# Values kept with a block of ones beside each head, so that one 128-column product gives sums and denominators in both attentions

## What was changed

Values of the prompt (`V_p`), of the latent tokens (`V_sa`, `V_sb`) and of the cache (`cv`) are stored as 192 columns for each pair of heads: head 0, a block of 64 ones, head 1. Columns 0 to 127 are then [head 0, ones] and columns 64 to 191 [ones, head 1]; one matmul of 128 columns gives sums in one half of the partitions and denominators in the other half, the halves swapped between the heads. The ones are written by GpSimd. The denominators must change partitions: ScalarE does it, with the Ln cut in two in the prompt attention, and with two copies in the latent attention, behind which VectorE takes the reciprocal in place. The multiplies are cut by head. Some buffers move for the larger values, and a cache load becomes two DMAs.

```diff
-        V_p = sb("V_p", O_ACT + 16384, (8, 1024))
+        V_p = sb("V_p", O_ACT + 16384, (8, 8, 192))
-        V_s = sb("V_s", O_ACT + 30720, (7, 1024))
+        V_sa = sb("V_sa", O_ACT + 32768, (4, 8, 192))
+        V_sb = sb("V_sb", O_WD, (3, 8, 192))
-        cv = ring("cv", [sb("cv0", O_SB + 3072, (4, 128)), sb("cv1", O_XSH + 8192, (4, 128))])
+        cv = ring("cv", [sb("cv0", O_SB + 3072, (4, 192)), sb("cv1", O_WD + 9216, (4, 192))])
...
+        def v_s(tc):
+            return V_sa[:, tc] if tc < 4 else V_sb[:, tc - 4]
+        def v_columns(v):
+            return v.rearrange("p a (t n) -> p a t n", t=3)[:, :, 0:3:2]
+        def of_heads(b):
+            return b.rearrange("p (a t n) -> p a t n", a=2, t=2)
...
@@ TensorE, prompt: weigh
                     for kc in range(2):
                         for h in range(2):
-                            po = h * 64
-                            pe.matmul(b[po:po + 64, 0:256], lhsT=V_p[:, seq * 2 + kc, hp * 128 + po:hp * 128 + po + 64],
-                                      rhs=pT[:, h, kc * 256:(kc + 1) * 256], start=kc == 0, stop=False, skip_group_check=True)
-                    for kc in range(2):
-                        for h in range(2):
-                            po = h * 64
-                            m = pe.matmul(b[po:po + 64, 256:512], lhsT=ones[:, 0:64],
-                                          rhs=pT[:, h, kc * 256:(kc + 1) * 256], start=False, stop=kc == 1,
+                            m = pe.matmul(b[:, h * 256:(h + 1) * 256], lhsT=V_p[:, seq * 2 + kc, hp, h * 64:h * 64 + 128],
+                                          rhs=pT[:, h, kc * 256:(kc + 1) * 256], start=kc + h == 0, stop=kc == 1,
                                           skip_group_check=True)
@@ TensorE, latent: weigh, cached keys (the local keys and the corner likewise)
-                        for h in range(2):
-                            po = h * 64
-                            pe.matmul(o[po:po + 64], lhsT=cv.tile(hp)[:, u, po:po + 64], rhs=pT[:, h], start=u == 0, stop=False,
-                                      skip_group_check=True)
-                        for h in range(2):
-                            po = h * 64
-                            m = pe.matmul(d[po:po + 64], lhsT=ones[:, 0:64], rhs=pT[:, h], start=u == 0, stop=False,
+                        for h, b in ((0, o), (1, d)):
+                            m = pe.matmul(b, lhsT=cv.tile(hp)[:, u, h * 64:h * 64 + 128], rhs=pT[:, h], start=u == 0, stop=False,
                                           skip_group_check=True)
@@ ScalarE, prompt: recip
-                    act.activation(out=t, in_=ot.tile(x)[:, 256:512], func=AF.Ln).then_inc(*LNR.up(x))
-                    act.wait_ge(*LNR.of(x))
+                    act.activation(out=t[0:64], in_=ot.tile(x)[64:128, 0:256], func=AF.Ln).then_inc(*LNR.up(x + (0,)))
+                    act.activation(out=t[64:128], in_=ot.tile(x)[0:64, 256:512], func=AF.Ln).then_inc(*LNR.up(x + (1,)))
+                    act.wait_ge(*LNR.of(x + (1,)))
                     act.activation(out=t, in_=t, func=AF.Exp, scale=-1.0).then_inc(*REC.up(x))
@@ ScalarE, latent
+                def sums(hp):
+                    t = rec_s.take(("s", hp))
+                    act.wait_ge(*MM.of(("pv", "s", hp, 6)))
+                    ...
+                    act.activation(out=t[0:64], in_=ot.tile(("s", hp))[64:128], func=AF.Copy).then_inc(*LNR.up(("s", hp, 0)))
+                    act.activation(out=t[64:128], in_=st.tile(("s", hp))[0:64], func=AF.Copy).then_inc(*LNR.up(("s", hp, 1)))
+
                 for hp in range(8):
                     for u in range(7):
+                        if hp > 0 and u == 1:
+                            sums(hp - 1)
@@ VectorE, prompt: finish
-                    dve.tensor_tensor(out=qT_p[:, hp, seq * 256:(seq + 1) * 256], in0=ot.tile(x)[:, 0:256], in1=rec_p.tile(x),
-                                      op=ALU.mult).then_inc(*OO.up(x))
+                    for h in range(2):
+                        po = h * 64
+                        m = dve.tensor_tensor(out=qT_p[po:po + 64, hp, seq * 256:(seq + 1) * 256],
+                                              in0=ot.tile(x)[po:po + 64, h * 256:(h + 1) * 256],
+                                              in1=rec_p.tile(x)[po:po + 64], op=ALU.mult)
+                    m.then_inc(*OO.up(x))
@@ VectorE, latent: recip and finish
                     if half == 0:
-                        rec_s.take(("s", hp))
-                        dve.wait_ge(*MM.of(("pv", "s", hp, 6)))
-                    h = slice(256 * half, 256 * half + 256)
-                    dve.reciprocal(out=rec_s.tile(("s", hp))[:, h], in_=st.tile(("s", hp))[:, h]).then_inc(*REC.up(n))
+                        dve.wait_ge(*LNR.of(("s", hp, 1)))
+                    t = rec_s.tile(("s", hp))[:, 256 * half:256 * half + 256]
+                    dve.reciprocal(out=t, in_=t).then_inc(*REC.up(n))
                 def finish(hp):
-                    for half in range(2):
-                        n = ("s", hp, half)
-                        h = slice(256 * half, 256 * half + 256)
-                        dve.wait_ge(*REC.of(n))
-                        dve.tensor_tensor(out=qT_s[:, hp, h], in0=ot.tile(("s", hp))[:, h], in1=rec_s.tile(("s", hp))[:, h],
-                                          op=ALU.mult).then_inc(*OO.up(n))
-                    ot.ended(("s", hp), OO, ("s", hp, 1))
-                    st.ended(("s", hp), OO, ("s", hp, 1))
+                    dve.wait_ge(*REC.of(("s", hp, 1)))
+                    for h, b in ((0, ot), (1, st)):
+                        rows = slice(h * 64, h * 64 + 64)
+                        dve.tensor_tensor(out=qT_s[rows, hp], in0=b.tile(("s", hp))[rows], in1=rec_s.tile(("s", hp))[rows],
+                                          op=ALU.mult).then_inc(*OO.up(("s", hp, h)))
+                        b.ended(("s", hp), OO, ("s", hp, h))
...
-                        if hp > 0 and u in (0, 1):
-                            recip(hp - 1, u)
+                        if hp > 0 and u in (1, 2):
+                            recip(hp - 1, u - 1)
                         if hp > 0 and u == 2:
                             finish(hp - 1)
@@ GpSimd
-                    pool.dma_start(out=cv.tile(hp), in_=cv_in[hp].rearrange("p (a b) -> p a b", a=4)).then_inc(
-                        *sig["cv_%d" % cv.number(hp)].up(hp, 16))
+                    for h in range(2):
+                        pool.dma_start(out=cv.tile(hp)[:, :, h * 128:h * 128 + 64],
+                                       in_=cv_in[hp].rearrange("p (a t n) -> p a t n", a=4, t=2)[:, :, h]).then_inc(
+                            *sig["cv_%d" % cv.number(hp)].up((hp, h), 16))
...
+                pool.wait_ge(*MM.of(("m", "s.0", 7, 1)))
+                pool.memset(V_p.rearrange("p a b n -> p (a b) n")[:, :, 64:128], 1.0).then_inc(*CST.up("ones_p"))
...
+            pool.memset(V_sa.rearrange("p a b n -> p (a b) n")[:, :, 64:128], 1.0).then_inc(*CST.up("ones_s"))
...
+            pool.memset(V_sb.rearrange("p a b n -> p (a b) n")[:, :, 64:128], 1.0).then_inc(*CST.up("ones_t"))
```

More of the change, by code:

```diff
@@ L207, in emit @@
         qT_p = sb("qT_p", O_ACT, (8, 1024))
-        V_p = sb("V_p", O_ACT + 16384, (8, 1024))
+        V_p = sb("V_p", O_ACT + 16384, (8, 8, 192))
         kT_p = [sb("kT_p0", O_A + 8192, (8, 512)), sb("kT_p1", O_B + 8192, (8, 512))]
-        pt_p = ring("pt_p", [sb("pT_p%d" % i, O_ACT + 32768 + 2048 * i, (2, 512)) for i in range(2)])
-        stg = ring("stg", [sb("stg%d" % i, (O_ACT + 36864 + 2048 * i) if i < 4 else O_SG + 2048, (512,), F32) for i in range(5)])
+        pt_p = ring("pt_p", [sb("pT_p%d" % i, O_ACT + 40960 + 2048 * i, (2, 512)) for i in range(2)])
+        stg = ring("stg", [sb("stg%d" % i, O_WD + 2048 * i, (512,), F32) for i in range(5)])
         rec_p = ring("rec_p", [sb("rec_p%d" % i, O_SG + 1024 * i, (256,), F32) for i in range(2)])
@@ L642, in weigh @@
                     pt_p.ended(x, MM, ("pv",) + x)
+                pe.wait_ge(*CST.of("ones_p"))
                 prior = None
@@ L658, in attend_s @@
             def attend_s():
-                pe.wait_ge(*CST.of("ident"))
+                pe.wait_ge(*CST.of("ones_c"))
                 pe.wait_ge(*L_BMC.of("bmc"))
@@ L710, in weigh @@
                         d = open_in(st, ("s", hp))
-                        pe.wait_ge(*landed(cv, "cv", hp))
+                        pe.wait_ge(*sig["cv_%d" % cv.number(hp)].of((hp, 1)))
                         if hp == 0:
@@ L731, in weigh @@
                             n = 128 if q0 < 0 else q1 - q0
[L732 to L741, removed]
+                            for h, b in ((0, o), (1, d)):
+                                m = pe.matmul(halo_cols(b) if q0 < 0 else b[:, q0:q1], lhsT=v_s(tc)[:, hp, h * 64:h * 64 + 128],
+                                              rhs=pT[:, h, c0:c0 + n], start=False, stop=False, skip_group_check=True)
```

(63 more changed lines are left out.)

## The program it belongs to

```python
def _dense_attn(q, k, v):                    # prompt tokens, per sequence of 256
        sc = jnp.einsum('bqhd,bkhd->bhqk', qi, k).astype(jnp.float32) * scale
        p = jax.nn.softmax(sc, axis=-1)
        return jnp.einsum('bhqk,bkhd->bqhd', p.astype(v.dtype), v)

def _na_latent(q, k, v, ck, cv, rpb):        # latent tokens: 8x16 neighbourhood + 512 cached keys
    s_loc = jnp.einsum('brqhd,brikhd->bhrqik', qg, kb).astype(jnp.float32) * scale + bias[None]
    s_ctx = jnp.einsum('brqhd,bnhd->bhrqn', qg, ck).astype(jnp.float32) * scale
    p = jax.nn.softmax(jnp.concatenate([s_loc, s_ctx], axis=-1), axis=-1)
    out = (jnp.einsum('bhrqik,brikhd->brqhd', p_loc, vb)
           + jnp.einsum('bhrqn,bnhd->brqhd', p_ctx, cv))
```

## The kernel as it stood

| | |
|---|---|
| time, median of 3 runs (lowest to highest) | 1421.07 us (1416.57 to 1426.9) |
| the profiled execution's own time / its span on the slowest core | 1418.33 us / 1416.8 us |
| TensorE busy | 1260.5 us (89%), 7322 matmuls |
| VectorE busy / ScalarE busy / GpSimd busy | 512.6 / 576.3 / 128.8 us |
| prompt attention (from first scores to last products) | about 737 to 864 us |
| latent attention | about 956 to 1112 us |
| mean granted TensorE clock, this core | 0.953 of full speed |

### Its profile

How to read it: one execution, slowest core, us unless ns; L and a number is a source line. 1 busy time by engine, 2 the same in 40 slices (tenths; PEclk the granted TensorE clock), 3 DMA queues, 4 the chain that set the end, 5 groups by cost and what they waited for, 6 DMA issues and landing times.

```text
span 1416.8 us, 21970 instructions; the slowest of 8 cores (1398.5 to 1416.8 us)
## 1 busy us (share of the span) xinstructions
PE 1260.5 (89%) x7322; PEld 615.6 (43%) x7450; DVE 512.6 (36%) x962; ACT 576.3 (41%) x1078; POOL 128.8 (9%) x249
## 2 busy tenths in 40 slices
PE   0685997999999989999988998989899999999795
PEld 0432334444444445555544454554334444444342
DVE  0657384452220056220084341453333432117103
ACT  3357245661112256112267654664344314333121
POOL 1100110001110101110000000111111000101100
PEclk9898568999999999999999999999999999999998
DMA  9839874357894635873644553565456244848961
GB/s 201 188 86 257 146 119 124 54 88 132 147 159 84 123 60 87 143 131 62 121 105 105 111 116 63 100 101 81 88 91 118 47 79 84 143 80 143 222 126 59
DMA packets 49115, 162.05 MB, mean 114 GB/s; under 512 B 5969, under 2 KB 12145, under 8 KB 48626
## 3 DMA queue, kind: packets, MB, share of 16 engines
q0 software_dynamic: 34752, 124.17, 51.8%
q1 hardware_dynamic: 14258, 36.48, 7.9%
HBM read 270.11 MB, written 14.68 MB: 201 GB/s over the span
## 4 chain that ended last, share of the span: by engine, by line
PE 75%; DMA 9%; issue 5%; DVE 5%; ACT 5%; POOL 0%; SPq 0%; DVEq 0%; ACTq 0%; POOLq 0%
PE ps L422 31%; PE ps L461 17%; PE ps L583 5%; PE ps L487 5%; DMA w<-guW 4%; PE ps L600 3%; PE ps L524 3%; DMA stage<-xtok_p 2%; DVE tn L1242 1%; PE ps L555 1%; PE ps L369 1%; PE ps L380 1%; DMA stage<-xtok_s 1%; DMA wd<-dW 1%; PE ps L390 1%
## 5 line engine op out<-in xcount | busy, mean ns | idle before, releaser
L422 PE MATMUL ps<-hT_p,w 128*128 128x512 bf16 x1367 | 315.6, 380 | 10.3 <-DMA w<-guW 6.1
L422 PEld LDWEIGHTS ps<-hT_p,w 128*128 128x128 bf16 x1408 | 132.0, 98 | 168.8 <-issue 21.0
L422 PE MATMUL ps<-hT_s,w 128*128 128x512 bf16 (+1 forms) x863 | 166.7, 347 | 12.2 <-DMA w<-guW 7.9
L913 ACT ACTIVATE sq<-ps 128x512 bf16<-128x512 f32 x112 | 63.9, 570 | 250.1 <-PE ps L461 200.6
L461 PE MATMUL ps<-act_p,wd 128*128 128x512 bf16 x688 | 155.5, 379 | 0.9
L934 ACT ACTIVATE sg<-ps 128x512 f32<-128x512 f32 (+1 forms) x110 | 61.4, 559 | 224.0 <-PE ps L422 223.8
L422 PEld LDWEIGHTS ps<-hT_s,w 128*128 128x128 bf16 x880 | 86.7, 99 | 87.1 <-issue 17.7
L461 PEld LDWEIGHTS ps<-act_p,wd 128*128 128x128 bf16 x704 | 68.5, 98 | 82.2
L1304 DVE TENSOR_TENSOR act_s<-sg,ps 128x512 bf16<-128x512 f32 (+1 forms) x66 | 40.0, 608 | 133.8 <-PE ps L422 130.1
L461 PE MATMUL ps<-act_s,wd 128*128 128x512 bf16 (+1 forms) x432 | 82.1, 346 | 4.3 <-DMA wd<-dW 3.8
L1119 ACT ACTIVATE pT_s<-ps 128x512 bf16<-128x512 f32 x112 | 60.7, 595 | 53.4 <-PE ps L698 30.6
(11 more groups left out here) (162 smaller groups left out, 1646.3 us busy)
## 6 DMA issues: line engine op xcount, KB each, us to landing
w<-guW POOLq DMA_DIRECT2D x77, 512.0 KB, 6.5
w<-adaW POOLq DMA_DIRECT2D x48, 512.0 KB, 8.1
wd<-dW POOLq DMA_DIRECT2D x28, 704.0 KB, 7.8
stage<-xtok_s SPq DMA_DIRECT2D x16, 512.0 KB, 7.2
w<-qkW POOLq DMA_DIRECT2D x16, 512.0 KB, 5.8
bm<-BM POOLq DMA_DIRECT2D x16, 384.0 KB, 6.1
wx<-guW POOLq DMA_DIRECT2D x11, 512.0 KB, 12.4
stage<-xtok_p SPq DMA_DIRECT2D x8, 512.0 KB, 13.8
```

The costliest lines, as they stand in the source:

```text
L422: m = pe.matmul(b[:, 0:w], lhsT=wt[:, half, dc], rhs=hT_t[g, blk][:, dc], start=dc == 0, stop=dc == 7)
L913: act.activation(out=t, in_=psum.tile(n)[:, 0:w], func=AF.Square).then_inc(*SQ.up(x))
```

## On the chip

Change in run time: +2.1%.

The changed kernel takes 1451.7 us (median of 4 runs, 1450.37 to 1453.31) against 1421.44 us (4 runs, 1416.57 to 1426.9). The ratio is 1.0212, 95% interval 1.0174 to 1.0251: it is slower by about 30 us.

What follows compares the result with a forecast made beforehand. TensorE, busy nearly all the time in both attentions, was taken to set the end. Prompt waits 8 plus latent pair changes 10 minus 1 for the products gave 17 us more, 1438 us; range 1423 to 1449, 8 in 10.

Steps and rivals of the forecast that it cites:

- TensorE's work hardly falls, 0 to 3 us in all.: Both attentions: paired 64-column products already run side by side, so the 128-column ones save only 0 to 3 us.
- The prompt's path grows by 0.75 us.: Prompt attention, behind a pair's last product: two Ln and two multiplies free the bank some 0.75 us later.
- TensorE already waits 9 times for that multiply, and once at the end; a few new waits; 8 us.: Prompt attention: existing waits for the multiply grow by 0.75 us each, plus a few new ones, costing about 8 us.
- 0.85 us of slack at a latent pair change, 1.6 us late, seven times, 10 us.: Latent attention: later reciprocals and two full multiplies overrun 0.85 us of slack by about 1.6 us; seven changes cost about 10.
- Fewer instructions free TensorE of issue gaps, 1413 us.: Strongest way to the other side: issue gaps of 0.2 us at each product vanish and delays are absorbed, giving 1413 us.
- the dense groups absorb both delays: Other half of the 1413 us way: dense groups absorb the delays of the prompt and latent attentions.
- The range: Whole kernel: 1423 to 1449 us, expected to hold the measured time 8 times in 10.

## Review

### Why the prediction was right in its direction and wrong in its size

The main cause of the measured outcome, a loss of 30 us: the new products leave one head's denominators in the wrong half of the partitions, and what brings them over stands on the path between a pair's last product and the next pair's first one, which waits for the single bank to come free. With the same new products and storage, and that path left as it was (such a kernel leaves out the move between the halves, so its outputs are not the reference's), the kernel took 0.9936 of the time before (interval 0.9893 to 0.9979); with the path of the change it takes 1.0212. The difference is some 39 us. The prompt attention's part was forecast at 8 us and came to 18.2 us; that is where the prediction failed. Below, a unit is one pair of heads of one sequence in the prompt attention, 32 in all; the old path is the one that the kernel had before the change.

- **"TensorE's work hardly falls, 0 to 3 us in all."** The reasoning held: two 64-column products ran side by side before, so the number of passes stays. The size was low. A prompt unit's products went from 0.56 to 0.43 us, since the return from the 64-column form cost a gap. The new products with the old path made the prompt attention about 2.5 us and the latent one 1.5 us shorter, and the whole kernel by about 9 us (3 to 15). In the prompt attention the distance from one unit to the next fell by 0.12 us or so where TensorE set the pace (3.69 to 3.57 us), and not at all where it ran at the path's own pace (2.71 us both times).
- **"The prompt's path grows by 0.75 us."** Right: from 1.41 to 2.25 us from the start of the Ln to the end of the multiply, 0.84 us more.
- **"TensorE already waits 9 times for that multiply, and once at the end; a few new waits; 8 us."** This is the step that failed: ten waits grown by 0.75 us each are 7.5 us, so the new waits were put at about half a microsecond, and they cost over 8. The path cost the prompt attention about 21 us (120.3 us with the new products and the old path, 141.1 us with the change), some 2 us of it through a lower granted clock (on a core that kept the full clock this stage took 139.1 us with the same code); net of the shorter products it is 18.2. Counted unit by unit between the traces before and after, the 13 units that had waited came about 10.6 us later in all, and the 18 that had not about 8.6 us. Two things were wrong in the count. The profile had put some waits of this kind down to other engines: 13 units waited over 0.1 us, not 9. And the 18 others were not safe: beyond the hand-over, which takes 0.57 us from the multiply's end to the product, they had 0.56 us of slack at most, under the 0.84 us by which the path grew. Four of them (core 4) had none, their product began 0.57 us after the multiply's end; the distance from the unit ahead was 2.72 us there and became 3.51 to 3.60 us. In the end 28 or 29 of 32 units waited. With only the Ln cut in two the stage took 130.4 us, with only the multiply cut 129.0 us, so the cost goes with the path's length and not with the load of one engine.
- **"0.85 us of slack at a latent pair change, 1.6 us late, seven times, 10 us."** The size came out near (11.1 us; seven times 1.6 would be 11.2), but the make-up did not, so this term was right by luck. Of the 0.85 us, 0.46 is the hand-over, so the slack was 0.39 us. Five changes of seven waited, 1.4 to 3.1 us each, 9.2 us together, and the scores waited 3.1 us more behind the copies, which the prediction did not have; shorter products took some back. The prediction named the copies, but its sum (974.3 + 3.5 + 1.3) gives them no time. With the later place of the reciprocals and the multiplies cut by head, but without the copies, the stage took 169.6 us against 165.2 us with the old path, so these two are worth 4 us, and the copies on ScalarE 9 us (178.4 us with them).
- **"Fewer instructions free TensorE of issue gaps, 1413 us."** The time is close to what the new products give when the path stays as it was (0.9936 of 1421 us is 1412 us), but the gap that went stood once for each group of 64-column products, at the return to full width, and not at each product. The other half of this way, that the dense groups absorb both delays, did not come: the path takes the gain back four times over.
- **The range** ended at 1449 us; of the 14 us between 1438 and 1451.7, 10 are the prompt attention's (18.2 for 8) and 1 the latent one's. The rest stays open: the rises of 4.5 us ahead of the attentions and of about 2 us between and behind them are of the size of the spread between cores and were not followed up.

### What to carry to other kernels

A product that also makes the denominators is only worth its place if they arrive in the partitions where they are used; a swap of halves costs full instructions, and here they fell on the one path that frees the bank. When a path behind a single buffer grows, the waits in the profile are a lower bound of the units it will delay: measure for every unit how long after the release its successor starts, and count all whose slack above the bare hand-over time is smaller than the growth. Read that from start and end times, since a wait's named releaser may be an engine that merely ended something at the same moment.

### What the runs showed of the hardware that was not expected

- From the end of VectorE's multiply to TensorE's next product: 0.57 us in the prompt attention, before and after the change, and 0.46 us in the latent one after it, wherever the product started at once. Why the two differ is not shown.
- Half the partitions take no less time: ScalarE's pass from PSUM took 0.38 us for 64 by 256 and 0.38 us for 128 by 256, VectorE's multiply 0.43 and 0.42 us. Here an instruction cut by partitions took its whole time twice (0.86 us for the two multiplies of a unit).
- A 64-column weight load is no cheaper than a full one: 106 ns against 98 ns. The Trainium skill, TensorEngine Tiling (Array Packing), Restrictions, says that column tiling disables the fast weight load; the two durations fit that, but no run here loads 64 columns in another form, so they do not show it.
- 7,295 more DMA packets (49,115 to 56,410), and 8,320 more under 512 bytes, cost no measurable time: with the new storage alone, which has these packets in full, the ratio was 0.9969 (0.9931 to 1.0008).
